# A hybrid decoder layer on eight cores: sums of squares of the first tiles, order of the first loads, eight convolutions, the final scaling and one gate moved

### Which function is being tuned?

```
h    = rmsnorm(x, g_mix)                       # over 2048 features
proj = h @ w_in                                # gate, x_lru, z, x|B|C, dt
xl   = causal_conv(x_lru, width 4);  hl = rglru(xl)     # gates r, i, linear scan
xbc  = silu(causal_conv(x|B|C, width 4))
y    = ssd_chunked(xs, dt, A, B, C, chunk 128) + d_skip * xs
mix  = concat(rmsnorm(hl * gelu(gate)), rmsnorm_by_group(y * silu(z))) @ w_out
x    = x + mix
x    = x + square(relu(rmsnorm(x, g_mlp) @ w_up)) @ w_down
out  = rmsnorm(x, g_final)
```

### What does the change do?

Tiles 0 to 2 are summed over the partitions straight from the four squares, without DVE's folds. For some quarters (`GAINS` lists those that stay) the gain goes from ACT into DVE's scaling, as four instructions instead of one. `pe_job` waits quarter by quarter for the scaled tile. The loads of tile 0 and slab 0 are issued in the first block, slabs 1 and 2 each wait until a tile of x has landed, and the dt weights wait for the third. Tiles 3 to 5 are squared one to three jobs later. The convs of M's last x chunk and of its C, eight over four groups, go from PE to DVE and from POOL's diagonals to scalar columns. The final scaling of part 0 goes from POOL to DVE. P's second gate moves from i = 5 to i = 6 on PE and ACT, and the DVE product behind it from i = 6 to i = 7.

```
+VEC_CONVS = [("M", g, t) for g in range(4) for t in (3, "C")]
+VEC_CONV_N, VEC_EVAC_N = {0: 3, 2: "C"}, {3: 3, 7: "C"}
-SQ_N = {n: [(t, 2 * x), (t, 2 * x + 1)] for t, x, n in ((3, 0, 4), (3, 1, 5), (4, 0, 7), (4, 1, 8), (5, 0, 11), (5, 1, 13))}
+SQ_N = {n: [(t, 2 * x), (t, 2 * x + 1)] for t, x, n in ((3, 0, 6), (3, 1, 7), (4, 0, 10), (4, 1, 11), (5, 0, 13), (5, 1, 14))}
+GAINS = {0: (0, 3), 1: (0, 3), 2: (0, 1, 3), 3: (0, 3), 4: (0, 3), 5: (0, 1, 3)}
...
         def const_sp(e, w):
             e.dma_start(out=cols, in_=cols_d).then_inc(*C_IN.ev("cols"))
+            sp_x(e, w, 0)
         def const_pool(e, w):
+            pool_slab(e, w, 0)
...
+        vcv = A.alloc([128, NU], F32)
...
-            w.wait_ge(DV, "xad", t, c)
-            e.matmul(ps_all[:, 6 + t % 2, 0:n], lhsT=ones_f, rhs=xsq[c % 2][:, 0, 0:n], start=c == 0, stop=c == 3).then_inc(*PE.ev("xst", t, c))
+            w.wait_ge(*((AC, "xsq", t, c) if t < 3 else (DV, "xad", t, c)))
+            for x in range(4 if t < 3 else 1):
+                i = e.matmul(ps_all[:, 6 + t % 2, 0:n], lhsT=ones_f, rhs=xsq[c % 2][:, x, 0:n], start=c == 0 and x == 0, stop=c == 3 and (x == 3 or t >= 3))
+            i.then_inc(*PE.ev("xst", t, c))
...
             for kc in range(16):
+                if kind != "O" and kc % 4 == 0:
+                    w.wait_ge(DV, *(("xq", t, kc // 4) if kc < 12 else ("xn", t)))
...
-                        if i in (4, 5):
-                            pe_gate(e, w, "P", h, i - 4)
+                        if i in (4, 6):
+                            pe_gate(e, w, "P", h, (i - 4) // 2)
...
+        def act_vec_conv(e, w, key):
+            kind, g, t = key
+            ch = ssd_channel(g, t)
+            w.wait_ge(DV, "cv", *key)
+            if g >= 2:
+                w.wait_ge(DV, "ya", g - 2, 8)
+                w.wait_ge(PO, "st", g - 2)
+            e.activation(out=dst_of(key)[:, 0:NU], in_=vcv, func=AF.Silu, bias=cols[:, C_CSB + ch:C_CSB + ch + 1], scale=1.0).then_inc(*AC.ev("cv", *key))
...
+                if c in GAINS[t]:
+                    w.wait_ge(AC, "xg", t, c)
+                    i = e.tensor_tensor(out=dst[:, 4 * c:4 * c + 4, c0:c0 + n], in0=xst[t % 3][:, 4 * c:4 * c + 4, 0:n], in1=rs[t % 2][:, 0:n].unsqueeze(1).to_broadcast([128, 4, n]), op=MUL)
+                else:
+                    for kc in range(4 * c, 4 * c + 4):
+                        i = e.scalar_tensor_tensor(out=dst[:, kc, c0:c0 + n], in0=xst[t % 3][:, kc, 0:n], scalar=cols[:, C_GMIX + kc:C_GMIX + kc + 1], in1=rs[t % 2][:, 0:n], op0=MUL, op1=MUL)
...
+        def dve_conv(e, w, key):
+            kind, g, t = key
+            u, ch, i = urM[M_NO[key] % 2], ssd_channel(g, t), VEC_CONVS.index(key)
+            new = vcv[:, SQ0:NU].rearrange("p (s t) -> p s t", t=4)
+            w.wait_ge(AC, "ev", *key, 1)
+            w.wait_ge(PO, "ux", *key)
+            w.wait_ge(DV, "xn", 5)
+            if i:
+                w.wait_ge(AC, "cv", *VEC_CONVS[i - 1])
+            for k in range(4):
+                tap = cols[:, C_CSW + 24 * k + ch:C_CSW + 24 * k + ch + 1]
+                for x, (out, src) in enumerate(((vcv[:, 0:SQ0], u[:, 1 + k:1 + k + SQ0]), (new, samples_of(u)[:, :, k:k + 4]))):
+                    if k == 0:
+                        op = e.tensor_scalar(out=out, in0=src, scalar1=tap, scalar2=None, op0=MUL)
+                    else:
+                        w.wait_ge(DV, "tap", k - 1, x, *key)
+                        op = e.scalar_tensor_tensor(out=out, in0=src, scalar=tap, in1=out, op0=MUL, op1=ADD)
...
-            e.dma_start(out=dtw, in_=w_dt.rearrange("p (k n) -> p k n", k=16)).then_inc(*DW_IN.ev("dtw"))
-            for k in range(NSLAB):
-                pool_slab(e, w, k)
+            for k in range(1, NSLAB):
+                for c in range(4):
+                    w.wait_ge(X_IN[4 * (k - 1) + c], "x", k - 1, c)
+                pool_slab(e, w, k)
...
+                if f >= 5:
+                    final_scale(e, w, 0, f - 5)
             dve_final_adds(e, w, 1, 15)
+            for f in range(11, 16):
+                final_scale(e, w, 0, f)
             for f in range(16):
-                final_scale(e, w, DV, 1, f)
+                final_scale(e, w, 1, f)
...
-            for f in range(16):
-                final_scale(e, w, PO, 0, f)
```

More of the change, by code:

```diff
@@ L75 @@
 CONVS = [CONV_AFTER[k] for k in ORDER if k in CONV_AFTER] + [(k, 4, h) for h in range(16) for k in "PM"]
-CONV_NO = {k: i for i, k in enumerate(CONVS)}
+VEC_CONVS = [("M", g, t) for g in range(4) for t in (3, "C")]
+VEC_CONV_N, VEC_EVAC_N = {0: 3, 2: "C"}, {3: 3, 7: "C"}
+PE_CONVS = [k for k in CONVS if k not in VEC_CONVS]
+CONV_NO = {k: i for i, k in enumerate(PE_CONVS)}
 P_ORDER, M_ORDER = list(P_NO), list(M_NO)
@@ L418, in build @@
         LB_END = A.off
+        vcv = A.alloc([128, NU], F32)
+        VCV_END = A.off
         A.off = LB
@@ L757, in mix_pe @@
                 for n, (key, ti) in enumerate(JOBS[p]):
-                    if p == 0 and n in (1, 2):
-                        for c in (2 * n - 2, 2 * n - 1):
+                    if p == 0 and n == 1:
+                        for c in range(4):
                             pe_sums(e, w, 2, c)
@@ L764, in mix_pe @@
                             pe_sums(e, w, t, c)
-                    if ti == 2 and key in CONV_AFTER:
+                    if ti == 2 and key in CONV_AFTER and CONV_AFTER[key] not in VEC_CONVS:
                         pe_conv(e, w, CONV_AFTER[key])
@@ L1068, in mix_act @@
                         act_chunk_exp(e, w, p - 1, EXP_N[p].index(n))
-                    if ti == 2 and key in CONV_AFTER:
+                    if ti == 2 and key in CONV_AFTER and CONV_AFTER[key] not in VEC_CONVS:
                         act_conv(e, w, CONV_AFTER[key])
+                    if 1 <= p <= 4 and n in VEC_EVAC_N:
+                        act_vec_conv(e, w, ("M", p - 1, VEC_EVAC_N[n]))
                     if p == 0:
@@ L1400, in mix_dve @@
             for t in range(3):
-                for c in range(4):
-                    dve_square_adds(e, w, t, c)
-                    if t:
-                        dve_xn(e, w, t - 1, [c])
-            dve_xn(e, w, 2, range(4))
+                dve_xn(e, w, t, range(4))
             for p in range(5):
@@ L1525, in mix_pool @@
         def mix_pool(e, w):
+            for k in range(1, NSLAB):
+                for c in range(4):
+                    w.wait_ge(X_IN[4 * (k - 1) + c], "x", k - 1, c)
+                pool_slab(e, w, k)
+            for c in range(4):
+                w.wait_ge(X_IN[8 + c], "x", 2, c)
             e.dma_start(out=dtw, in_=w_dt.rearrange("p (k n) -> p k n", k=16)).then_inc(*DW_IN.ev("dtw"))
-            for k in range(NSLAB):
-                pool_slab(e, w, k)
             e.dma_start(out=scT, in_=st_sc).then_inc(*SC_IN.ev("sc"))
@@ L1531, in mix_pool @@
                 for n, (key, ti) in enumerate(JOBS[p]):
-                    if ti == 0 and key in CONV_AFTER:
+                    if ti == 0 and key in CONV_AFTER and CONV_AFTER[key] not in VEC_CONVS:
                         pool_diag(e, w, CONV_AFTER[key])
@@ L1620, in mix_sp @@
         def mix_sp(e, w):
-            for t in range(6):
+            for t in range(1, 6):
                 sp_x(e, w, t)
@@ L1969, in dve_final_adds, with final_scale @@
                 e.tensor_tensor(out=acc[:, c0:c0 + m], in0=acc[:, c0:c0 + m], in1=sqf[k % NSQ][:, 0:m], op=ADD).then_inc(*DV.ev("fadd", part, f, x))
-        def final_scale(e, w, own, part, f):
+        def final_scale(e, w, part, f):
             t0, n, pieces = PARTS[part]
             w.wait_ge(AC, "frstd", part)
-            e.tensor_tensor(out=ybuf[:, f, t0:t0 + n], in0=ybuf[:, f, t0:t0 + n], in1=rstdL[:, t0:t0 + n], op=MUL).then_inc(*own.ev("out", part, f))
+            e.tensor_tensor(out=ybuf[:, f, t0:t0 + n], in0=ybuf[:, f, t0:t0 + n], in1=rstdL[:, t0:t0 + n], op=MUL).then_inc(*DV.ev("out", part, f))
         def s6_pool(e, w):
@@ L1991, in s6_pool @@
                 e.dma_start(out=place, in_=w_down[3, f // 2, :, 2048 * (f % 2):2048 * (f % 2) + 2048].rearrange("p (k n) -> p k n", k=16)).then_inc(*WE_IN[f - 6].ev("we", f))
-            for f in range(16):
-                final_scale(e, w, PO, 0, f)
         def s6_store(e, w, q, part, f):
             t0, n, pieces = PARTS[part]
-            w.wait_ge(DV if part else PO, "out", part, f)
+            w.wait_ge(DV, "out", part, f)
             e.dma_start(out=y_out[f, :, t0:t0 + n], in_=ybuf[:, f, t0:t0 + n]).then_inc(*Y_OUT[q].ev("y", part, f))
@@ L2011, in s6_sp @@
             mix_end(w)
+        stage(const_pe, const_act, const_dve, const_pool, const_sp)
         def pe_program(e, w):
```

34 lines of the change are left out of this document (20 added, 14 removed).

### Where does the old version spend its time?

How to read it: one execution, slowest core, us unless ns; L and a number is a source line. 1 busy time by engine, 2 the same in 40 slices (tenths; PEclk the granted TensorE clock), 3 DMA queues, 4 the chain that set the end, 5 groups by cost and what they waited for, 6 DMA issues and landing times.

```text
span 2465.0 us, 40353 instructions; the slowest of 8 cores (2455.0 to 2465.0 us)
## 1 busy us (share of the span) xinstructions
PE 2326.0 (94%) x16032; PEld 1465.4 (59%) x16032; DVE 1141.6 (46%) x1842; ACT 956.1 (39%) x1349; POOL 409.8 (17%) x659
## 2 busy tenths in 40 slices
PE   2699999999998899999999999999999999999996
PEld 1356666666665566566566566666666666666663
DVE  3532664737547767677630464133213311331257
ACT  6664564636658875456643321100110011001233
POOL 0122322212322122222300000000000000000105
PEclk9799999999999999999999999999999999999998
DMA  7524435443343277897566564444444444444623
GB/s 199 146 36 76 80 62 89 74 74 79 64 81 79 49 145 172 193 213 166 146 143 123 124 132 69 72 75 69 70 76 69 69 69 77 69 75 72 96 42 146
DMA packets 163897, 244.06 MB, mean 99 GB/s; under 512 B 34144, under 2 KB 110688, under 8 KB 163712
## 3 DMA queue, kind: packets, MB, share of 16 engines
q0 software_dynamic: 39168, 134.33, 33.4%
q1 hardware_dynamic: 123392, 105.67, 15.5%
q10 hardware_dynamic: 1152, 1.48, 0.2%
HBM read 338.71 MB, written 37.05 MB: 152 GB/s over the span
## 4 chain that ended last, share of the span: by engine, by line
PE 83%; ACT 6%; DVE 4%; issue 3%; DMA 3%; SPq 1%; DVEq 0%; ACTq 0%
PE ps L571 31%; PE ps L1776 19%; PE ps L1794 14%; PE ps L1763 5%; PE ps L591 5%; PE ps L1808 4%; ACT arena L813 1%; ACT arena L807 1%; PE ps L605 1%; DMA s_ssd<-arena 1%; DMA arena<-xp 1%; ACT arena L1024 1%; ACT L1024 1%; PE ps L732 1%; DMA u_dram<-arena 1%
## 5 line engine op out<-in xcount | busy, mean ns | idle before, releaser
L571 PE MATMUL ps<-arena 128*128 128x364 bf16 (+4 forms) x6048 | 977.5, 318 | 20.9 <-DVE arena L1114 16.2
L571 PEld LDWEIGHTS ps<-arena 128*128 128x128 bf16 (+1 forms) x6048 | 581.5, 98 | 353.8 <-issue 28.2
L1776 PE MATMUL ps<-arena 128*128 128x364 bf16 (+1 forms) x3072 | 475.6, 317 | 0.0
L1776 PEld LDWEIGHTS ps<-arena 128*128 128x128 bf16 x3072 | 300.2, 98 | 174.9 <-issue 0.6
L1844 ACT ACTIVATE arena<-ps 128x728 f32<-128x728 f32 (+1 forms) x128 | 72.9, 622 | 755.2 <-PE ps L1776 755.2
L1794 PE MATMUL ps<-arena 128*128 128x364 bf16 (+1 forms) x2304 | 356.3, 317 | 0.0
L1794 PEld LDWEIGHTS ps<-arena 128*128 128x128 bf16 x2304 | 225.2, 98 | 130.7
L1916 DVE TENSOR_TENSOR arena<-arena 128x1088 bf16<-128x1088 f32 x64 | 82.6, 1291 | 381.2 <-ACT arena L1844 381.2
L1484 POOL TENSOR_SCALAR arena<-arena 128x128 bf16<-128x128 bf16 x304 | 212.2, 710 | 2.4
L1475 POOL DMA_DIRECT2D arena<-w_in x77 | 43.0, 560 | 765.7 <-PE ps L571 581.8
L1931 DVE TENSOR_TENSOR arena<-ps,arena 128x728 f32<-128x728 f32 x96 | 65.0, 719 | 223.9 <-PE ps L1794 223.9
(11 more groups left out here) (220 smaller groups left out, 2278.3 us busy)
## 6 DMA issues: line engine op xcount, KB each, us to landing
arena<-w_in POOLq DMA_DIRECT2D x77, 512.0 KB, 7.1
arena<-w_up POOLq DMA_DIRECT2D x64, 512.0 KB, 5.4
arena<-w_down POOLq DMA_DIRECT2D x64, 512.0 KB, 5.4
arena<-ac_dram SPq DMA_DIRECT2D x32, 512.0 KB, 8.1
s_ssd<-arena SPq DMA_DIRECT2D x16, 1024.0 KB, 10.8
arena<-w_out POOLq DMA_DIRECT2D x32, 512.0 KB, 6.0
arena<-xm SPq DMA_DIRECT2D x12, 728.0 KB, 10.1
arena<-xr SPq DMA_DIRECT2D x16, 544.0 KB, 4.2
```

Source lines behind the costliest of these rows:

```text
L571: i = e.matmul(out, lhsT=wt[:, kc, :], rhs=xn[:, kc, c0:c0 + n], start=kc == 0, stop=kc == 15)
L1776: m = e.matmul(bks[:, ti, 0:nt], lhsT=sl[:, kc, :], rhs=hpT[:, kc, t0:t0 + nt], start=kc == 0, stop=kc == 15)
```

### What were the times without the change?

| | |
|---|---|
| median of three runs | 2464.44 us (2461.25 to 2464.47) |
| profiled execution: own time / span | 2466.5 us / 2465.0 us (cores: 2455.0 to 2465.0) |
| PE, PEld busy | 2326.0 us (94%), 1465.4 us (59%) |
| DVE, ACT, POOL busy | 1141.6 us (46%), 956.1 us (39%), 409.8 us (17%) |
| share of the longest chain: PE / ACT / DVE / DMA | 83% / 6% / 4% / 3% |
| longest wait of PE for one group | 55.1 us, PE's sums (L548) for DVE's folds (L1124) |

### What did the forecast say?

PE was taken as busy almost throughout from 220 us, except the start, the last 45 us and the LRU-head round; 25.7 + 15.0 + 9.3 = 50.0 off the 2465.0 span, median forecast 2415, range 2403 to 2436.

### Faster or slower?

New time over old: 0.9841, so faster.

The changed kernel took 2428.73 us, the median of five runs (2425.26 to 2430.42 without one run in which the cores of a die showed a lower granted clock; such runs are left out of the ratios, and such cores out of the tables). Its ratio to the kernel before is 0.9841, 95% interval 0.9808 to 0.9873: by it some 39 us less, where 49.4 were forecast (2464.44 to 2415). The time lies in the range of 2403 to 2436, over its middle, and outside the 2405 to 2426 that were given a chance of 0.60.

What follows compares the result with a forecast made beforehand.

Steps and rivals of the forecast that it cites:

- term 1: Start: x tile 0 issued first, unfolded sums and split gains bring job 17's end from 157.26 to 131.6; 25.7 us off.
- term 2: Eight convs moved from PE to DVE save 1.88 us each on PE; 15.0 us off, 5 as low end.
- term 3: Final scaling on DVE instead of POOL: second-part rows at PE's 2.44, end at 2452.0 instead of 2461.32; 9.3 us off.
- term 4: P's second gate one job later: PE's wait moves from the gate to the chunk product; 0 us, ends -5 and +2.
- Quarter 0 is there at 7.3: Start: first quarter of x tile 0, issued from about 1.5, lands after the old 5.8 from issue to use.
- From there ACT sets the pace, as it did before: Start, after job 5's end at 69.8: ACT's squares and gains for tiles 3 to 5 pace PE, job 17 at 131.6.
- The rival of the low level: PE stays at its low clock level through the start's sums, 1.49 each: 2451 us; chance 0.08.
- The cover that I named: DVE's idle time at a round's start, 18.82 us up to a chunk's first product, hides its two convs.
- The slower rival: POOL's work stretches DVE's convs 3.9 times, to 15.7 us each, 61 us in four rounds: 2476 us; chance 0.015.
- half a start: The start gives only half, x being later or ACT's waits for the two square buffers adding up: 2428 us; chance 0.12.

Runs made afterwards that it cites:

- the slabs up front: Changed kernel with POOL's second and third slab and the dt weights issued without waiting for x tiles 0 to 2; ratio 0.9880 to the kernel before.
- the run with POOL: Changed kernel with the final scaling of the first part of the outputs on POOL again; ratio 0.9891 to the kernel before.

### Why the prediction came out as it did

The sum was 50.0; by the steps above it is 39.0: term 1 gave 17.5 (232.8 before against 215.3 with the convs still on PE), term 2 13.3, term 3 8.2, term 4 nothing. The misses are 8.2, 1.7 and 1.1.

- **Term 1, x.** "Quarter 0 is there at 7.3" holds only with the slab out of the way (7.16). I gave the one slab beside it a price in bytes, for the whole of tile 0, and none for the first quarter and none in order: the slab stands in the first stage, and that stage did not end before it had landed. The first square was 5.3 us late on core 7; faster sums (0.79 and 0.70 each, where I took 1.3 for four of each tile) left 2.3 of it at the end of tile 1's sums (41.92 against 39.6), and at job 5's end it was 3.1, 72.88 against 69.8.
- **Term 1, tiles 3 to 5: the step that failed.** "From there ACT sets the pace, as it did before" put 61.8 between job 5's end and job 17's, as much as before (95.65 to 157.26). It took 66.6, and these 4.8 with the 3.1 above are 7.9 of the 8.2 missing. ACT's row alone did not set the pace: ACT stood 17.32 us ahead of it, because the change also moves these squares behind later jobs. I carried that move into the order of events and priced ACT's row alone, not the turn between the engines: a square waits for the sum two squares back, which PE has behind jobs and convs, the sum waits for DVE's fold, and PE then stands and runs the next job at its low level (4.82 for 16 matmuls at 85.08). At the old places the same stretch takes 55.0, less than the 61.8 that I carried over. The move that I passed over without a price cost 10 us, a quarter of what the whole change brought.
- **What else made the 17.5.** Gains on ACT again cost 6 us at round 1, the slabs up front 2.5, the folds 3. The early issue of x and the wait quarter by quarter were not taken back by themselves; what they are worth is not shown.
- **The rival of the low level** (2451) fell. Unfolded sums do raise PE's clock, as tile 1's 0.70 each shows; it is the folded ones of tiles 0 and 1 that stay at 1.50. By the Trainium skill, "TensorE: Matmul & The Clock Gate", Part 1, sustained activity releases the half rate; the trace agrees for the sums of the start.
- **Term 2.** 13.3 of 15.0. The cover that I named held in every round: DVE's second conv ends at 219.7, as its first products start. What was missed lies elsewhere, 1.34 in round 1, where the conv had covered ACT's decays of dt on PE; nothing in the prediction asked what a conv on PE was covering.
- **The slower rival** (POOL stretching the convs 3.9 times) fell: 0.91 + 4.26 for a conv, inside the 5.0 to 5.5. In the end stage the same stretch is there and goes when POOL's work goes, as the run with POOL shows.
- **Term 3.** DVE against PE came out as worked: rows 2.44 apart, and 43.66 from the fifth row of part 1 (2377.39, the row that stood at 2408.44 before) to the last scaling's end (2421.05), where 2452.0 - 2408.44 = 43.6 was forecast. The miss of 1.1 is the last store in the main: 4.55 behind the last scaling, against 3.7 before.
- **Term 4.** Nothing, and the wait went where it was said to go.

The rival of "half a start" had 0.12, and 17.5 of 25.7 is nearer to it than to the forecast's centre. Its time of 2428 is nearly the one measured, and what it named, x late and ACT waiting for the two square buffers, is near to what the rows show; that the time agrees so closely is luck, as 2.8 of the 11.0 missing are terms 2 and 3, which it left whole. The range held because it had room for this rival. The working of the start went step by step through its first 60 us and carried the 80 behind them over from before; the give-back lay there.

### What carries over to other kernels?

When a change makes a stage earlier, re-ask of each order written by hand behind it whether it still fits, and follow the ring of waits (square, fold, sum, buffer) through every queue that it passes; an engine that idles 17 us ahead of a busy stretch is the place to look. A load put into an early stage to be early can hold that stage's end: ask what the stage waits for before it closes. What an instruction covered is part of the price of taking it away.

### What did the runs show of the chip beyond that?

**A stage's end waits for POOL's DMA.** On each core of the changed kernel the second stage starts some 0.4 behind the landing of the slab, and with the slab in the second stage it started at 6.05 to 6.68; on core 0, the end by DVE's memset, the issue by POOL's row, and the 9.6 us to landing:

```profile
11.57 0.09 DVE L1454 MEMSET arena<- 128x3 bf16 x2 [5.41 <-PEq L270]
```
```profile
1.55 0.67 POOL L1529 DMA_DIRECT2D arena<-w_in  x1 [0.86 <-PEq L270]
```
```profile
arena<-w_in POOLq DMA_DIRECT2D x1, 512.0 KB, 9.6
```

1.55 + 9.6 is 11.15, and 11.57 is 0.42 behind. x, which SP issued in the same stage from 1.51 on, did not hold it: on this core its first two quarters took 10.4 to land (median), so that one of them landed behind 11.57.

**The same wait can cost nothing or up to 2.9 us.** Ahead of the second half of the output projection (L1763 before, L1822 after) PE stands 3.54 in both kernels. On six of eight cores before, that half took 118.6, on the other two 120.3 and 121.5; on all eight cores after, 120.0 to 121.3. The windows of the first 10 us, before (core 5) and then after (core 7):

```profile
1367.00:1377.00 10.00, 9.72 (x63) 6.18 (x64) 1.86 (x3) 1.11 (x1) 0.00 (x0) 1.00 0.18 36
```
```profile
1333.00:1343.00 10.00, 9.45 (x44) 5.25 (x45) 0.00 (x0) 1.29 (x2) 0.00 (x0) 0.70 0.19 39
```

44 matmuls instead of 63 at a granted clock of 0.70 instead of 1.00. Nothing in the order differs there. What decides it stays open; it is a reason to compare stages over eight cores and not one core's span.
